# Scattering expert outputs in two rounded parts, with a place matrix made on TensorE and the scatter ahead of the gather

### What does this kernel compute?

```python
e_w = jax.nn.softmax(e_val, axis=-1) * g_val          # top 2 in the top group
combine = jnp.sum(jax.nn.one_hot(e_idx, N_EXPERTS) * e_w[..., None], axis=1)   # 256 x 16
for e in range(N_EXPERTS):                            # D = 2048, D_EXPERT = 512
    h = jax.nn.silu(xt @ w_gate[e]) * (xt @ w_up[e])
    out = out + combine[:, e:e + 1] * (h @ w_down[e])
...
h = layer_norm(DN_ALPHA * h + ffn, ln2_g[l], ln2_b[l])
```

### What does the change do?

- `y`, the block's output, was copied as it is and scattered with 8 matmuls of 32-bit floats. Now ScalarE scales it by the slot's weight and rounds it (`y_hi`), VectorE makes the rest (`y_lo`), and the scatter is 16 matmuls of the rounded type with a 0/1 matrix.
- That 0/1 matrix (`place`) and the weight of every slot are made on TensorE, in each block, from one-hot matrices that VectorE makes with tokens on partitions (`marked`, `weighed`). The spread rows and the two passes over 256 columns per block go.
- The scatter of tokens 0 to 127 stands ahead of the next block's gather.
- Expert 0's first one-hot matrix is made from the ranks alone, ahead of the block table; the table's sort is cut into parts around it.
- The two loads of gain and shift are issued behind the first nine weight units; the copy of `h` ordered by features for tokens 0 to 127 goes ahead of the second half of the router.

```diff
 # VectorE, routing
+                tt(hot, iota[:]..., counts[:, :, 0:1]..., ALU.is_equal)
+                eng.drain()
+                tt(hot, hot, M[:, 2, :, 0:1]..., ALU.mult).then_inc(first_hot.sem, 1)
                 tt(over[:], ps[:, 1, 32:48]..., limits[:]..., ALU.is_gt)
...
-                mark(first_hot.sem)
 # SyncE
                 for u in range(PER_E * E):
+                    if u == SLOTS:
+                        eng.wait_ge(rows_zero.sem, rows_zero.at(l, 1))
+                        eng.dma_start(gain_1, ln1_g[l:l + 1].to_broadcast([P, D])).then_inc(gb1_loaded.sem, 16)
+                        eng.dma_start(shift_rows[0:P:BLK, :], ...).then_inc(gb1_loaded.sem, 16)
 # TensorE
+                def scatter_rows(bank, c, t):
+                    r0 = BLK * c
+                    for i, y in enumerate((y_hi, y_lo)):
+                        last = eng.matmul(ps[:, bank, :], place[r0:r0 + BLK, t * P:t * P + P], y[r0:r0 + BLK, :],
+                                          start=(i == 0), stop=(i == 1), tile_position=(r0, 0))
+                    return last
                 def scatter(g, t):
...
                     for c in range(4):
                         eng.wait_ge(added, g * 8 + 4 * t + c + 13)
-                        eng.matmul(ps[:, 4 + c, :], place[r0:r0 + BLK, t * P:t * P + P], yraw[r0:r0 + BLK, :],
-                                   start=True, stop=True, tile_position=(r0, 0)).then_inc(sc_done, 1)
+                        scatter_rows(4 + c, c, t).then_inc(sc_done, 1)
+                def place_block(g):
+                    eng.wait_ge(weighed_ready, g + 1)
+                    for t in range(NT):
+                        for c in range(4):
+                            r0 = BLK * c
+                            last = eng.matmul(ps[r0:r0 + BLK, 1, P + t * P:P + t * P + P], marked[:, t, :], ident[:],
+                                              start=True, stop=True, tile_position=(0, r0))
+                    for t in range(NT):
+                        for c in range(4):
+                            r0 = BLK * c
+                            last = eng.matmul(ps[r0:r0 + BLK, 1, P + T:P + T + 1], weighed[:, t, :], ones[:, 0:1],
+                                              start=(t == 0), stop=(t == 1), tile_position=(0, r0))
+                    last.then_inc(place_done, 1)
...
                     last.then_inc(gu_done, 1)
+                    scatter(g, 0)
                     gather(hot_ready, g + 1, xrow_done)
-                    scatter(g, 0)
...
                             scatter(g, 1)
+                            place_block(g)
 # ScalarE, per block
-                    copy_of(y_done, g + 1, yraw, 2, y_ready)
+                    eng.wait_ge(place_done, g + 1)
+                    eng.activation(place[:], ps[:, 1, P:P + T], ACT.Copy).then_inc(place_ready, 1)
+                    eng.activation(slot_weight, ps[:, 1, P + T:P + T + 1], ACT.Copy)
+                    eng.drain()
+                    eng.wait_ge(y_done, g + 1)
+                    eng.activation(y_hi[:], ps[:, 2, :], ACT.Identity, scale=slot_weight).then_inc(y_ready, 1)
 # VectorE, per block
+                def rest(g):
+                    eng.wait_ge(y_ready, g + 1)
+                    eng.scalar_tensor_tensor(y_lo[:], ps[:, 2, :], slot_weight, y_hi[:].bitcast(F32), ALU.mult, ALU.subtract
+                                             ).then_inc(y_rest, 1)
...
                     g = g0 + j
+                    weigh()
                     add_block(g, 0)
                     take_rows(xT_done, g + 1)
                     add_block(g, 1)
-                    place_rows()
-                    mark(hot_ready)
+                    mark()
+                    rest(g)
                     hidden(g + 1)
```

More of the change, by code:

```diff
@@ L144, in trunk @@
         wr = area(64, KD * 32).rearrange("p (k n) -> p k n", k=KD)
-        hT_r = area(66, KD * T).rearrange("p (k t) -> p k t", k=KD)
+        hT_r = area(48, KD * T).rearrange("p (k t) -> p k t", k=KD)
         wb = area(66, KD * 32).rearrange("p (k n) -> p k n", k=KD)
@@ L150, in trunk @@
         h_k = area(66, NT * D).rearrange("p (t k q) -> p t k q", t=NT, k=KD)
[L151 to L155, removed]
+        xrow, xe = area(64, 512), area(85, 512)
+        y_hi, y_lo = part("y_hi", [P, 512], arena_at + 48 * 1024), part("y_lo", [P, 512], arena_at + 52 * 1024)
+        shift_rows = area(54, 512)
+        place = part("place", [P, T], arena_at + 50 * 1024)
+        marked, weighed = (area(51, 4 * BLK)[:, i * NT * BLK:(i + 1) * NT * BLK].rearrange("p (t s) -> p t s", t=NT)
+                           for i in range(2))
+        slot_weight = area(51, 4 * BLK + 1)[:, 4 * BLK:4 * BLK + 1]
         wide = area(74, D)
@@ L159, in trunk @@
         block_iota = area(87, 3 * BLK)[:, 2 * BLK:3 * BLK]
-        slot_col = area(87, 3 * BLK + 1)[:, 3 * BLK:3 * BLK + 1]
+        place_iota = area(87, 4 * BLK)[:, 3 * BLK:4 * BLK]
         par_rows = area(60, P)
@@ L207, in trunk @@
         key, expert_at, tabf = small(475, (1, 16))[:, 0, :], small(491, (1, 16))[:, 0, :], small(294, (3, 16))
-        sorted_by, sorted_blocks = small(0, (16, 16)), lgp.rearrange("p (e n) -> p e n", e=16)
-        table_by = area(60, 512).rearrange("p (r e n) -> p r e n", r=2, e=16)
+        sorted_by, sorted_blocks = small(0, (16, 16)), area(52, 256).rearrange("p (e n) -> p e n", e=16)
+        table_by = area(54, 512).rearrange("p (r e n) -> p r e n", r=2, e=16)
         t32 = sb("t32", [P, 2, NT, 16])
@@ L257, in trunk @@
         eps_ready = semaphore("eps_ready")
-        place_last, sc_last, last_added, std_last = (
-            signal("place_last", 1), signal("sc_last", 4 * NT), signal("last_added", 4 * NT), signal("std_last", NT))
+        sc_last, last_added, std_last = (
+            signal("sc_last", 4 * NT), signal("last_added", 4 * NT), signal("std_last", NT))
         var_ready, std_ready = semaphore("var_ready"), semaphore("std_ready")
@@ L289, in trunk @@
             signal(n, 1) for n in ("logits_done", "ex_in", "ex_ready", "m_ready", "ranks_done", "tab_ready"))
-        yraw_zero, hk_ready = signal("yraw_zero", 1), signal("hk_ready", NT)
-        spread_done, spread_ready, wts_ready = (signal(n, 1) for n in ("spread_done", "spread_ready", "wts_ready"))
+        rows_zero, hk_ready = signal("rows_zero", 1), signal("hk_ready", NT)
+        weighed_ready, place_done, y_rest = semaphore("weighed_ready"), semaphore("place_done"), semaphore("y_rest")
         tab_first = signal("tab_first", 1)
@@ L398, in _ @@
                 eng.wait_ge(mix_split.sem, mix_split.at(l, 4))
-                eng.dma_start(gain_1, ln1_g[l:l + 1].to_broadcast([P, D])).then_inc(gb1_loaded.sem, 16)
-                eng.wait_ge(yraw_zero.sem, yraw_zero.at(l, 1))
-                eng.dma_start(yraw[0:P:BLK, :], ln1_b[l].rearrange("(c n) -> c n", c=4)).then_inc(gb1_loaded.sem, 16)
                 def weights(w, e):
@@ L411, in _ @@
                     e, i = u // PER_E, u % PER_E
+                    if u == SLOTS:
+                        eng.wait_ge(rows_zero.sem, rows_zero.at(l, 1))
+                        eng.dma_start(gain_1, ln1_g[l:l + 1].to_broadcast([P, D])).then_inc(gb1_loaded.sem, 16)
+                        eng.dma_start(shift_rows[0:P:BLK, :], ln1_b[l].rearrange("(c n) -> c n", c=4)).then_inc(gb1_loaded.sem, 16)
                     if e == FIXED and i == 0:
@@ L508, in _ @@
                 if l + 1 < L:
-                    eng.wait_ge(place_last.sem, place_last.at(l, 1))
+                    eng.wait_ge(last_added.sem, last_added.at(l, 4 * NT))
                     eng.memset(c_wa2, 0.0)
@@ L565, in _ @@
             load_parameters(eng, 0)
-            eng.drain().then_inc(y_ready, 1)
             eng.drain().then_inc(added, 16)
@@ L700, in logits_evac, with by_features @@
                     eng.activation(lgp[:, t * P:t * P + P], ps[:, 4, t * P:t * P + P], ACT.Copy).then_inc(lgp_ready.sem, 1)
+                def by_features(t):
+                    eng.activation(h_k[:, t], h[:, t, :].rearrange("a (p k) -> a k p", k=KD), ACT.Copy
+                                   ).then_inc(hk_ready.sem, 1)
                 root(2 * l + 1, 0)
@@ L704, in _ @@
                     half_evac(0, b)
+                by_features(0)
                 logits_evac(0)
@@ L709, in _ @@
                 logits_evac(1)
-                for t in range(NT):
-                    eng.activation(h_k[:, t], h[:, t, :].rearrange("a (p k) -> a k p", k=KD), ACT.Copy
-                                   ).then_inc(hk_ready.sem, 1)
+                by_features(1)
                 eng.wait_ge(ex_in.sem, ex_in.at(l, 1))
@@ L722, in _ @@
                 copy_of(first_gathered.sem, first_gathered.at(l, 1), xrow, 3, first_rows.sem)
-                eng.wait_ge(spread_done.sem, spread_done.at(l, 1))
-                eng.activation(rows.rearrange("p r t -> p (r t)"), banks(4, 2), ACT.Copy).then_inc(spread_ready.sem, 1)
```

(113 more changed lines are left out.)

### Where does the old version spend its time?

The page is one execution under the profiler, slowest core; times in us unless marked ns, Lnnn a source line. Parts: engine busy times, 40 slices in busy tenths (PEclk is TensorE's granted clock), DMA queues, the critical chain, the costliest instruction groups (busy, mean ns, idle before and its releaser), DMA issues.

```text
span 1726.3 us, 35347 instructions
## 1 busy us (share of the span) xinstructions
PE 1566.4 (91%) x14820; PEld 1059.3 (61%) x14821; DVE 917.4 (53%) x1442; ACT 522.7 (30%) x602; POOL 48.4 (3%) x36
## 2 busy tenths in 40 slices
PE   8999999998899999967699999999998999986664
PEld 8999899885444444322299999998743444432221
DVE  7657655646455445421476476466464554542134
ACT  4553443424121121110264543533231212111011
POOL 0004000000000000000000040000000000000000
PEclk9999999999999999987999999999999999998888
DMA  8653455588999999999975445555989999999996
GB/s 305 203 174 132 154 169 193 189 311 364 421 422 422 421 422 415 423 422 421 409 235 180 158 139 168 165 185 195 384 361 421 421 422 422 422 421 422 422 422 276
DMA packets 138933, 545.18 MB, mean 316 GB/s; under 512 B 23036, under 2 KB 26336, under 8 KB 88552
## 3 DMA queue, kind: packets, MB, share of 16 engines
q1 hardware_dynamic: 138468, 544.05, 80.8%
q10 hardware_dynamic: 388, 0.04, 0.0%
HBM read 541.96 MB, written 2.10 MB: 315 GB/s over the span
## 4 chain that ended last, share of the span: by engine, by line
PE 73%; SPq 15%; DMA 7%; DVE 3%; issue 1%; ACT 1%; DVEq 0%; ACTq 0%
PE ps L809 24%; PE ps L1049 13%; PE ps L966 10%; SPq L434 9%; PE ps L1067 7%; DMA room<-in_w_down_dram 6%; SPq L438 6%; PE ps L806 5%; PE ps L1032 4%; PE ps L1013 3%; PE ps L1021 1%; PE ps L885 1%; SPq L311 0%; PE ps L1058 0%; PE ps L935 0%
## 5 line engine op out<-in xcount | busy, mean ns | idle before, releaser
L1049 PE MATMUL ps<-room 128*32 128x256 f32 x6016 | 373.1, 405 | 106.2 <-DMA room<-in_w_up_dram 100.1
L1119 DVE TENSOR_TENSOR w_lo<-room,w_hi 128x2048 fp32r<-128x2048 f32 (+1 forms) x121 | 280.4, 2327 | 232.8 <-ACT w_hi L522 232.2
L1049 PEld LDWEIGHTS ps<-room 128*32 128x32 f32 x6016 | 201.4, 116 | 291.5 <-DMA room<-in_w_up_dram 121.7
L809 PE MATMUL ps<-hT_hi,w_hi 128*128 128x256 f32 x1152 | 330.5, 287 | 0.9 <-DVE w_lo L1119 0.7
L809 PE MATMUL ps<-hT_hi,w_lo 128*128 128x256 f32 x1152 | 327.3, 284 | 0.0
L809 PE MATMUL ps<-hT_lo,w_hi 128*128 128x256 f32 x1152 | 327.1, 284 | 0.0
L522 ACT ACTIVATE w_hi<-room 128x2048 fp32r<-128x2048 f32 x120 | 228.4, 1914 | 228.3 <-PE ps L809 102.2
L1119 DVE TENSOR_TENSOR h<-h,ps 128x512 f32<-128x512 f32 x376 | 232.9, 682 | 99.3 <-PE ps L1032 99.3
L809 PEld LDWEIGHTS ps<-hT_hi,w_hi 128*128 128x128 f32 x1152 | 222.4, 193 | 3.8 <-issue 2.4
L809 PEld LDWEIGHTS ps<-hT_hi,w_lo 128*128 128x128 f32 x1152 | 222.6, 193 | 0.7 <-issue 0.5
L809 PEld LDWEIGHTS ps<-hT_lo,w_hi 128*128 128x128 f32 x1152 | 222.4, 193 | 0.0
(11 more groups left out here) (249 smaller groups left out, 1401.6 us busy)
## 6 DMA issues: line engine op xcount, KB each, us to landing
room<-in_w_gate_dram SPq DMA_DIRECT2D x128, 1024.0 KB, 20.0
room<-in_w_up_dram SPq DMA_DIRECT2D x128, 1024.0 KB, 22.1
room<-in_w_down_dram SPq DMA_DIRECT2D x128, 1024.0 KB, 18.6
room<-in_w_in_dram SPq DMA_DIRECT2D x88, 1024.0 KB, 5.0
room<-in_w_out_dram SPq DMA_DIRECT2D x32, 1024.0 KB, 5.0
room<-in_ln_g_dram SPq DMA_DIRECT2D x5, 1024.0 KB, 6.1
room<-in_ln_b_dram SPq DMA_DIRECT2D x3, 1024.0 KB, 7.2
h<-in_x_dram SPq DMA_DIRECT2D x4, 512.0 KB, 6.4
```

The lines of the kernel that those rows point to most:

```text
L809: last = eng.matmul(ps[:, b + o // 2, (o % 2) * T:(o % 2) * T + T], w_[:, o * P:o * P + P], x_[:, kk, :], start=opens and o % 2 == 0, stop ...
L1049: last = eng.matmul(ps[r0:r0 + BLK, 0, 0:2 * P], xe[:, x0:x0 + BLK], unit_gu(u)[:, :, k, c * P:c * P + P], start=(i == 0 and k == 0), stop ...
L1119: return eng.tensor_tensor(o, a, b, op)
```

### How long did it take before?

| | before |
| --- | --- |
| median of 3 runs | 1731.06 us |
| the profiled execution | 1728.15 us, span 1726.3 us |
| TensorE matmul busy | 1566.4 us, 91% |
| VectorE busy | 917.4 us, 53% |
| ScalarE busy | 522.7 us, 30% |
| DMA, mean | 316 GB/s |
| granted TensorE clock, mean | 0.966 |

### What was expected?

It took the weight stream (about 422 GB/s) and, in two-block experts, a full TensorE as the bounds. 1731.1 - 6.6 (start) + 20 (blocks) + 1.4 (end) gave about 1745 us, range 1722 to 1763.

### Did it help?

New time over old: 1.0112, so slower.

The changed kernel takes 1751.87 us (median of 3 runs, 1749.02 to 1752.97), against 1731.06: a ratio of 1.0112, 95% interval 1.0096 to 1.0129. It is slower by about 21 us. The profiled execution after is the slowest of its three, so the two spans differ by more, 24.7 us.

A forecast was written before the change was run, and what follows sets the result against it.

The forecast's parts named there:

- the stream's lead: Two-block experts: DMA needs 29.8 us per expert, TensorE 30.9; the DMA's lead is gone near 683 us, rate dipping to 388.
- The block's sum: Each block: cheaper scatters, added place matmuls and the exposed copy of gathered rows together add 0.8 us.
- Two scatters in rounded parts: Each block: a scatter falls from about 1.1 us to 0.7 to 0.8, so -0.7 us for two.
- Place matmuls: Each block: the 8+8 matmuls of the place matrix add 0.9 us, estimated from the router's 32 records taking 1.08 us.
- The order: Each block: scatter ahead of gather leaves the 0.60 us copy of gathered rows over just one transpose, +0.6 us.
- 15 and 13 blocks and 2 us of slack: Two-block experts, layers 0 and 1, slack allowed in layer 1: block growth gives +12 and +8 us.
- The start: First gather no longer waits for the sorted table, beginning near 406.1 instead of 409.5 us: -3.3 us per layer, -6.6 in all.
- The end: Behind the copy, the rest of the split adds a DVE pass of about 0.7 us: +1.4 us in both layers.

### Why was the prediction right, and where its sum was not?

**Main cause.** The change makes the kernel slower because the scatter of tokens 0 to 127 stands ahead of the gather. Behind the gather it ran while ScalarE copied the gathered rows for 0.60 us, and cost nothing: in the changed kernel TensorE needs 3.21 us from the gather's start to the down projection with the scatter inside, and 3.23 us without it. Ahead of the gather it comes on top. With only these two calls swapped back the changed kernel took 1730.1 us, where the kernel before takes 1733.9 on the same chip; the kernel before with only these two calls swapped took 1752.0 in place of its 1731.5. The change as a whole measured 1751.9 against 1731.1.

**How 0.6 us in a block become 21 us.** The prediction said that TensorE and the weight stream are almost level while experts have two blocks, that the stream's lead is used up near 683 us, and that time added to a block then delays the stream. That held, and with it the direction. The DMA needs 29.8 us for an expert's weights at 422 GB/s, TensorE twice a block. At 15.48 us a block the ring's slots absorbed the difference over eight experts, 8 x (2 x 15.48 - 29.8) = 9 us, with a single dip to 388 GB/s at the end. The table gives by how much other block lengths exceed these 9 us in the same estimate, and what the stream lost in 160 us of a layer, which is near it:

| us a block | estimate above 9 us | lost by the stream |
| --- | --- | --- |
| 15.29, order put back | none | none in either layer |
| 15.60, place matmuls left out in layer 1 | 2 | 2.8, layer 1 |
| 16.08, the change | 10 | 11.4 and 9.5, layers 0 and 1 |
| 16.23, only the order changed | 12 | 11.1 and 8.2, layers 0 and 1 |

Lost stream time did not come back. In the profiled pair layer 1 starts 16.3 us later after the change and takes 7.9 us longer up to its last down projection; the stream's loss, which was 0.8 us and nothing before, is most of the first and all of the second.

**The block's sum.** The prediction added 0.8 us to a block: less for the scatters, more for the place matmuls, more for the copy that lies open. The block grew by 0.60 us. Term by term:
- Two scatters in rounded parts: predicted -0.7, measured -0.78 us. With the order put back the gather-to-down stretch is 3.21 us in place of 3.60, and the second scatter 0.73 in place of 1.12. The scatter by itself went from 1.14 to 0.68 us, but the first one had been hidden except for 0.37 us, so less than that came back there. Four matmuls of 32 rows in the four row tiles took 0.52 us (those of `y_hi`) and 0.41 us (`y_lo`) together, where one takes 0.39: they run side by side. The Trainium skill, "TensorE: Matmul & The Clock Gate", section "Why this matters for your kernels", says that matmuls with few contraction rows run concurrently in distinct row groups, with 3.07 times the rate for four. This trace agrees in kind, 4 x 0.39 us being 3.0 and 3.8 times the two measured times.
- Place matmuls: predicted 0.9 from the router's matmuls of the same form, measured 0.58 us in the timeline, where they overlap the scatter ahead and the projection behind. Leaving out fourteen of sixteen in layer 1 took 0.51 us off a block.
- The order: predicted 0.6, measured 16.08 - 15.29 = 0.79 us in the changed kernel and 16.23 - 15.48 = 0.75 in the kernel before. The prediction priced the idle time behind the gather. The right price is what had been hidden: in the changed kernel the scatter's whole 0.68 us and another 0.11 us, by which what follows gate and up starts later when it is the scatter (7.02 us after their start) and not the gather (6.91 us); in the kernel before, 0.77 of the scatter's 1.14 us.

The three add up to 0.59 us, against the 0.60 of the block, and they say what the prediction did not: without the reordering the change makes a block shorter, 15.29 against 15.48 us. The rounded scatter pays for the place matmuls. The prediction treated the place matmuls as the largest cost; they are affordable, and the swap is what hurts.

The prediction gave the blocks 20 us in all, and the stream lost 20 us more than before in the two stretches. That is partly luck. With its 15 and 13 blocks and 2 us of slack, the measured 0.60 us would have given 15 us: the growth of a block was put too high, and the lag that it adds up to too low.

**The start, the step that failed.** The prediction gave 3.3 us back in each layer for a first gather that no longer waits for the sorted table. The mechanism is there where the granted clock stays at 1.00. In layer 1 of the run with only the order put back, the first gather starts 385.49 us behind the layer's first projection in place of 388.90, so 3.4 us earlier, and the first slot is reloaded 3.5 us earlier; that layer then took 2.0 us less than before. These are its gather and that of the kernel before (the layers start at 870.49 and 870.85 us):

```profile
1255.98 1.92 PE L1022 MATMUL ps<-room 128*32 128x512 f32 x16
...
1259.75 1.92 PE L1013 MATMUL ps<-room 128*32 128x512 f32 x16 [2.15 <-DVE room L1119]
```

What the prediction left out is the clock. In the profiled run of the change it stood at 0.50 (1.2 GHz) from 396 to 412 us, in the routing of layer 0. TensorE's matmuls there took up to 1.9 times as long, the first gather followed them without a pause at 410.91 us, 1.4 us later than before, and the first slot was reloaded at 418.71 against 416.50. In layer 1 the clock fell for a shorter time (0.74 from 1264 to 1268 us) and the first reload was 1.2 us earlier in its layer. So 6.6 us were expected from the start, and in this run it cost 1 us. With the order put back the clock was 1.00 from 400 to 412 us, the gather of layer 0 began at 406.88, close to the 406.1 that was forecast, and the reload came at 415.26, only 1.2 us earlier, because the clock fell to 0.58 behind it.

Why the clock falls is open. From 396 to 400 us it is at 0.50 to 0.85 in all five traces of kernels with the new routing, and at 1.00 in both traces without it (the kernel before and its swap of two lines); in the routing of layer 1 it falls in three of the five. It fell in the same stretch with the loads and the ordered copy put back, so it falls without these parts of the change too. That is one trace of each kernel, so it is a hint and not a proof. Two more parts of the change lie behind 396 us and can bear only on the second fall, the 0.58 from 412 us: the matmuls that keep TensorE busy ahead of the first gather are four in place of nine, and the matmuls that spread the rows, which ran for 1.95 us ahead of the first gate and up, are gone, with 1.64 us of idle time in their place. No run puts them back.

**A second theory that fell.** In the changed kernel VectorE multiplies the second half of `h` by the gain behind the first block's hidden product, TensorE waits 2.83 us for it in the first scatter of the down projection, and the clock drops. That looked like 8 us. With loads, ordered copy and multiplications put back this wait was gone and the kernel took 1750.0 us (1746.6 to 1751.5), 1.0100 times the kernel before against 1.0112 for the change, with intervals that overlap. With the order put back too, it took 1734.1 us against 1730.1 with the order alone: once the order is right, putting these parts back costs 4 us, in part because the early gather then waits 2.08 us for the ordered copy in layer 1.

**The end** was priced at 1.4 us in both layers together for the pass that makes the low part. From the last down projection to the end of the span it is 22.7 us after (1728.26 to 1751.0) and 22.2 before (1704.06 to 1726.3), so 0.5 us in layer 1. In layer 0, from there to the first projection of layer 1, it is 18.2 us (868.97 to 887.17) against 17.1 (853.79 to 870.85), so 1.1 us. Another 1.7 us went ahead of that in layer 0, where the last block's gate and up ran at half the clock and its scatter lay open ahead of the gather.

The sum came to 1745 against 1751.9 measured. The 6.6 us of the start that did not come are about that difference, while the block's terms erred in both directions.

### What carries over to other kernels?

Independent work behind an operation whose result another engine must copy out is free as long as TensorE would wait for the copy anyway: a scatter of 0.68 us was free here, and 0.77 us of one of 1.14 us. Moving it ahead costs all that had been hidden, so price a reordering by what the moved work had been hiding behind. Where a full DMA stream and a full engine run side by side, ask how much lag the ring can absorb: here blocks of 15.48 us cost the stream next to nothing, and beyond that the extra time of each block was paid. When a change has several parts, swap its cheapest part alone, in both kernels: here two lines carried the whole result. When two variants were run on the same chip, compare them with each other and not only each with the kernel before: that is how the 4 us of the start show.

### What was not expected of the hardware?

- The granted clock fell to 0.50 in the routing of layer 0 for some 16 us of the profiled run, where the kernel before kept 1.00 although its idle time ahead of the same transposes was longer (2.19 us against 1.76 us). The turn of half the tokens took 3.7 us instead of 2.1.
- Eight rounded matmuls of 32 x 128 x 512 that add up in pairs take 0.68 us on four row tiles, 0.6 of the 1.14 us of four plain ones. So here two parts of the rounded type are cheaper than one of plain 32-bit floats.
